# Even heads: key and query activated under one ScalarE table, both roots under the next, the query's constant inside the root

## What was changed

ScalarE's order in a head is new: the query's silu and square come ahead of the key's root, under the table that the key's silu uses; then one table load, the key's root, the two decay exponentials (in the other order) and the query's root. TensorE sums the query's squares between tiles 5 and 7 of unit 1, ahead of the key's product, and not behind it. The factor 128 ** -0.5 of the query goes into its root, as scale 128 and a bias of 128 times EPS, and VectorE's operation for `qT` has two inputs and one multiplication left.

```diff
@@ even_scalar
-            def inverse_root(name, bank, scale):
+            def inverse_root(name, bank, scale, e=0):
...
-                                                bias=eps[:, 0:1], scale=scale), name + "_ln")
+                                                bias=eps[:, e:e + 1], scale=scale), name + "_ln")
...
             e_act.done(nc.scalar.activation(sq[:, :], ks[:, :], ACT.Square), "k_sq")
-            load_table(LN_EXP)
             e_pool.wait(act, h, "df")
             e_act.done(nc.scalar.activation(dt_[:, :], dm[:, :], ACT.Relu, scale=-1.0), "dt_lo")
             e_act.wait(act, h, "dt_lo")
             e_act.done(nc.scalar.activation(dm[:, :], dm[:, :], ACT.Relu), "dm_lo")
             evacuate_conv(act, phase, i, 0, cbuf)
-            e_pe.wait(act, h, "l2k")
-            inverse_root("k", 0, 1.0)
-            e_act.wait(act, h, "dm_lo")
-            e_act.done(nc.scalar.activation(dm[:, :], dm[:, :], ACT.Exp, scale=-1.0), "dm")
             ahead(split_hi, act, phase, i, 2)
-            e_act.done(nc.scalar.activation(dt_[:, :], dt_[:, :], ACT.Exp, scale=-1.0), "dt")
-            load_table(SILU)
             e_dve.wait(act, h, "cq")
             e_act.done(nc.scalar.activation(qs[:, :], cs[:, :], ACT.Silu), "qs")
+            e_pe.wait(act, h, "l2k")
             e_act.wait(act, h, "qs")
             e_act.done(nc.scalar.activation(sq[:, :], qs[:, :], ACT.Square), "q_sq")
             load_table(LN_EXP)
+            inverse_root("k", 0, 1.0)
+            e_act.wait(act, h, "dm_lo")
+            e_act.done(nc.scalar.activation(dt_[:, :], dt_[:, :], ACT.Exp, scale=-1.0), "dt")
+            e_act.done(nc.scalar.activation(dm[:, :], dm[:, :], ACT.Exp, scale=-1.0), "dm")
             e_pe.wait(act, h, "l2q")
             e_dve.wait(act, h, "kT")
-            inverse_root("q", 2, 1.0)
+            inverse_root("q", 2, float(DN_D), 2)
             load_table(SILU)
@@ even_vector
-            step(nc.vector.scalar_tensor_tensor(out=qT[:, :], in0=qs[:, :], scalar=DN_D ** -0.5, in1=std[:, :],
-                                                op0=ALU.mult, op1=ALU.mult), "qT")
+            step(nc.vector.tensor_tensor(qT[:, :], qs[:, :], std[:, :], ALU.mult), "qT")
@@ even_tensor
             squares(0, "l2k")
-            U(1, 0, 6)
+            U(1, 0, 5)
+            e_act.wait(pe, h, "q_sq")
+            squares(2, "l2q")
+            U(1, 5, 7)
 
             e_dve.wait(pe, h, "kT")
             by_chunk(0, lambda c: at(kT, c), lambda c: at(kT, c))
             e_pe.done(mm(mx[0:TS, 1, 0:TS], kT[:, TP:T], kT[:, TP:T]), "kk")
-            e_act.wait(pe, h, "q_sq")
-            squares(2, "l2q")
-            U(1, 6, 8)
+            U(1, 7, 8)
             e_dve.wait(pe, h, "A")
```

More of the change, by code:

```diff
@@ L292 @@
 A_DVE = ("zero", "gate", "sum", "ad", "relu", "softplus", "neg", "g", "gc0", "gc")
-E_PE = ("rows", "l2k", "kk", "l2q", "tk", "kq", "P1", "P2", "Q2", "P4", "Q4", "P8", "Q8", "tv", "P16", "Q16",
+E_PE = ("rows", "l2k", "l2q", "kk", "tk", "kq", "P1", "P2", "Q2", "P4", "Q4", "P8", "Q8", "tv", "P16", "Q16",
         "P32", "Q32", "P64", "Q64",
@@ L296 @@
         "os", "onorm", "Ss")
-E_ACT = ("gr", "eg", "ks", "k_sq", "dt_lo", "dm_lo", "k_ln", "k_inv", "dm", "dt", "qs", "q_sq", "q_ln", "q_inv",
+E_ACT = ("gr", "eg", "ks", "k_sq", "dt_lo", "dm_lo", "qs", "q_sq", "k_ln", "k_inv", "dt", "dm", "q_ln", "q_inv",
          "p2", "p4", "p8", "vs", "p16", "p32", "p64", "yah", "uu0", "uu1", "uu2", "us_", "uu3", "o_sq", "o_ln", "o_inv", "ybh")
@@ L336, in build @@
         cols = sb(ctx, "cols", [ROWS_1 + ROWS_2])
-        eps = sb(ctx, "eps", [2])
+        eps = sb(ctx, "eps", [3])
         dtb, nega = sb(ctx, "dtb", [DN_H]), sb(ctx, "nega", [DN_H])
@@ L2139, in _ @@
             nc.vector.memset(eps[:, 0:1], EPS)
+            nc.vector.memset(eps[:, 2:3], EPS * DN_D)
             nc.vector.memset(eps[:, 1:2], GN_EPS).then_inc(s_eps, 1)
```

## The program it belongs to

```python
def l2norm(x):
    return x * lax.rsqrt(jnp.sum(x * x, axis=-1, keepdims=True) + EPS)

# even_mixer
qkv, conv_qkv_new = causal_dwconv(jnp.concatenate([q, k, v], axis=-1), conv_qkv_prev, conv_qkv_w)
qkv = jax.nn.silu(qkv.astype(F32))
q, k, v = jnp.split(qkv, 3, axis=-1)
q = l2norm(split_heads(q, DN_HEADS)) * (DN_HEAD_DIM ** -0.5)
k = l2norm(split_heads(k, DN_HEADS))
...
o, s_new = gated_delta_chunked(q, k, v, g, beta, delta_prev.astype(F32), DN_CHUNK)
```

## Where the time went without the edit

| | |
|---|---|
| time, median of 3 runs | 1825.43 us (1823.38 to 1825.53) |
| the profiled execution's own time | 1834.16 us |
| its span | 1832.4 us |
| TensorE matmul busy | 1761.0 us (96%) |
| VectorE busy | 1037.1 us (57%) |
| GpSimd busy | 992.4 us (54%) |
| ScalarE busy | 765.4 us (42%) |
| mean granted TensorE clock | 0.971 |
| normalised key `kT`, first head and fourth head | starts at 72.7 us and at 379.8 us |

### Its profile

How to read it: one execution, slowest core, us unless ns; L and a number is a source line. 1 busy time by engine, 2 the same in 40 slices (tenths; PEclk the granted TensorE clock), 3 DMA queues, 4 the chain that set the end, 5 groups by cost and what they waited for, 6 DMA issues and landing times.

```text
span 1832.4 us, 33269 instructions
## 1 busy us (share of the span) xinstructions
PE 1761.0 (96%) x12827; PEld 1698.9 (93%) x12827; DVE 1037.1 (57%) x1403; ACT 765.4 (42%) x1218; POOL 992.4 (54%) x1119
## 2 busy tenths in 40 slices
PE   8999999998899999999999999999997999999997
PEld 6898898987899999999999999999997999999996
DVE  3445454455874585575463454455357764774764
ACT  4625234252654354254333244233336552552451
POOL 3434435353887587584433443343345985785762
PEclk8899998998999999999999999999998999999998
DMA  5113131222133224223341442343242232233221
GB/s 156 47 35 82 34 82 34 70 58 60 40 96 108 64 87 118 68 78 84 110 117 55 130 122 66 101 133 94 73 134 77 81 104 81 71 104 92 81 81 52
DMA packets 254342, 154.03 MB, mean 84 GB/s; under 512 B 5136, under 2 KB 246549, under 8 KB 254240
## 3 DMA queue, kind: packets, MB, share of 16 engines
q1 hardware_dynamic: 239888, 140.25, 26.7%
q10 hardware_dynamic: 14352, 12.39, 2.1%
HBM read 138.26 MB, written 14.36 MB: 83 GB/s over the span
## 4 chain that ended last, share of the span: by engine, by line
PE 32%; issue 17%; POOL 14%; DVE 10%; DMA 4%; ACT 2%; POOLq 0%; DVEq 0%; ACTq 0%; SPq 0%
PE acc L561 19%; POOL ring_lo L553 8%; PE acc L904 7%; DVE w_sum L1189 4%; POOL ring_lo L797 3%; PE mx L904 3%; DMA raw<-in_ffn_w_up 2%; DMA raw<-in_ffn_w_gate 1%; DVE raw L1189 1%; PE mx L2208 1%; POOL t_lo L1124 1%; DVE ring_lo L792 1%; POOL ring_lo L1681 1%; PE mx L1559 0%; DVE h_raw L1264 0%
## 5 line engine op out<-in xcount | busy, mean ns | idle before, releaser
L553 POOL TENSOR_TENSOR ring_lo<-raw,ring_hi 128x256 fp32r<-128x256 f32 x372 | 291.5, 814 | 417.9 <-ACT ring_hi L545 417.9
L797 POOL TENSOR_TENSOR ring_lo<-raw,ring_hi 128x256 fp32r<-128x256 f32 (+1 forms) x432 | 396.7, 943 | 123.3 <-ACT ring_hi L784 121.8
L561 PE MATMUL acc<-xn_hi,ring_hi 128*128 128x288 f32 x1328 | 311.7, 317 | 9.1 <-DVE x L1275 2.6
L561 PE MATMUL acc<-xn_hi,ring_lo 128*128 128x288 f32 x1328 | 291.3, 302 | 0.0
L561 PE MATMUL acc<-xn_lo,ring_hi 128*128 128x288 f32 x1328 | 290.2, 301 | 0.0
L784 ACT ACTIVATE ring_hi<-raw 128x512 fp32r<-128x512 f32 (+1 forms) x272 | 164.4, 613 | 210.9 <-PE acc L561 127.8
L561 PEld LDWEIGHTS acc<-xn_hi,ring_hi 128*128 128x128 f32 x1328 | 218.0, 194 | 25.0 <-issue 11.8
L561 PEld LDWEIGHTS acc<-xn_hi,ring_lo 128*128 128x128 f32 x1328 | 220.3, 194 | 0.0
L561 PEld LDWEIGHTS acc<-xn_lo,ring_hi 128*128 128x128 f32 x1328 | 219.1, 193 | 0.0
L797 POOL TENSOR_TENSOR ring_lo<-w_sum,ring_hi 128x256 fp32r<-128x256 f32 x160 | 149.1, 952 | 66.6 <-ACT ring_hi L784 66.6
L545 ACT ACTIVATE ring_hi<-raw 128x1024 fp32r<-128x1024 f32 x101 | 106.3, 1055 | 165.2 <-PE acc L561 164.6
(11 more groups left out here) (384 smaller groups left out, 3943.9 us busy)
## 6 DMA issues: line engine op xcount, KB each, us to landing
raw<-in_odd_w_in SPq DMA_DIRECT2D x48, 512.0 KB, 3.9
raw<-in_ffn_w_gate SPq DMA_DIRECT2D x44, 512.0 KB, 3.8
raw<-in_ffn_w_up SPq DMA_DIRECT2D x44, 512.0 KB, 3.8
raw<-in_ffn_w_down SPq DMA_DIRECT2D x32, 512.0 KB, 4.0
raw<-in_even_w_in SPq DMA_DIRECT2D x29, 512.0 KB, 4.1
r_s<-in_state_ret SPq DMA_DIRECT2D x8, 1024.0 KB, 5.6
raw<-in_odd_w_out SPq DMA_DIRECT2D x16, 512.0 KB, 3.7
out<-r_s ACTq DMA_DIRECT2D x8, 1024.0 KB, 4.5
```

The lines of the kernel that those rows point to most:

```text
L553: ins = nc.gpsimd.tensor_tensor(w_lo[:, d, piece], raw[:, s, piece], w_hi[:, d, piece].bitcast(F32), ALU.subtract)
L561: ins = nc.tensor.matmul(out, w, mv[:, tokens], start=first and n == 0, stop=last and n == 2)
L797: ins = nc.gpsimd.tensor_tensor(ring_lo[:, r, piece], src[:, piece], ring_hi[:, r, piece].bitcast(F32), ALU.subtract)
```

## On the chip

Slower: a run takes 1.4% more time than it did.

The changed kernel takes 1853.88 us (median of 4 runs, 1849.60 to 1854.98), against 1825.48 us for the kernel before (median of 4 runs, 1823.38 to 1836.72): a ratio of 1.0142, 95% interval 1.0110 to 1.0173. It is slower by 28 us. The loss lies in the even heads: the profiled execution (1853.02 us, span 1851.2 us) is 18.8 us longer in its span than the one before, and 18.1 us of that is there when the fourth even head ends. The ratios in this document are those on record with their intervals; they are not quotients of the medians, which lie up to 0.3% away.

What follows compares the result with a forecast made beforehand. No engine was taken as full: in even heads TensorE follows a chain through ScalarE and VectorE. Some 2 us a head, eight in four heads, taken as 7.4 for later masks, gave 1818 us, within 1810 to 1823.5.

Steps and rivals of the forecast that it cites:

- some 2 us in each of four heads: Even heads: two table loads fewer each gain some 2 us per head, eight in all, taken as 7.4.
- the plain product of 0.76 us ends at 182.6 instead of 184.65 us: Second head, query's scaling on VectorE: as a plain product it takes 0.76 us and ends at 182.6, not 184.65 us.
- the old product's 1.83 us: Query's scaling before the change: 1.83 us against 0.76 us for the key's same-sized product, gating next products until 184.65 us.
- the wait for the query's squares: TensorE, second head: the squares' wait of 1.86 us disappears, as they run near 176 us.
- TensorE waited 0.75 us for the key: Second head, new wait: TensorE, done near 178.6, waits about 0.9 us for the normalised key at 179.45.
- the chain up to the masked product: Second head: the key's product (1.31 us) and VectorE's masking after it end near 181.8 us.
- The other side: Strongest way to a slower kernel: only 1 us a head, giving 1829.5 us; chance of slower 0.08.
- later masks: GpSimd's masks start about 0.8 us later; in the slower case the key's 3.5 us delay paces the inverse through them.
- a new drop of TensorE's clock: Slower case: the new wait for the key lowers TensorE's clock as the old wait for the squares did.

## Afterwards

### Why the prediction was wrong

The forecast was 1818 us, 7.4 us faster, from some 2 us in each of four heads. Measured were 1853.88 us, 28 us slower.

- **The step that failed**: "the plain product of 0.76 us ends at 182.6 instead of 184.65 us". The product of query and root takes 7.69 us in three of four heads. That is the main cause of the slowdown: with the one addition that GpSimd waits for this product before its first mask, the kernel took 1825.52 us, a ratio to the kernel before of 1.0004, with everything else left as changed. The change moved the product from the tail of GpSimd's row of operations to its head. Both are released by the same masked product; in those three heads GpSimd was first by 0.04 to 0.05 us, and VectorE, which reads two SBUF tiles, got its turn only in the first gap of GpSimd's row, behind nine operations. In the fourth head VectorE was first, by 0.05 us, and the product took 0.76 us.
- **The price read from the profile before**: the old product's 1.83 us, against 0.76 us for the key's, was taken as the price of its form with the constant. It held a wait of about 1.1 us behind one GpSimd mask operation (182.77 to 184.03 us; the product ran from 182.82 to 184.65 us). The constant alone, in the old order, left a plain product of 1.83 us (median) and a time of 1824.79 us, ratio 1.0008 (0.9979 to 1.0037). The profile before held the sign: the same form on tiles of the same size, at the end of the head, takes 0.82 us:

```profile
L2116 DVE SCALAR_TENSOR_TENSOR yf<-oT,cols,std x4: 818/819/820, 145.6 to 449.8; 128x576 f32<-128x576 f32 x4
```

- **What was right**: the wait for the query's squares fell from 1.86 to 0.66 us, where none was forecast, and TensorE waited 0.75 us for the key, where 0.9 us was forecast; both TensorE's tiles and the key came about 1 us later than forecast. Eight table loads went.
- **What was mis-sized before the failing step**: the chain up to the masked product ended 17.1 us behind the head's first row copy, where the forecast had 15.5 (181.8 less 166.28). About 1.0 us of that is the query's convolution, beside a weight split that now starts earlier, and some 0.6 us the key's decay times beta: it took 1.57 us instead of 0.69 and ended at 186.97 us, 0.6 us behind the key's product, so that the masked product had to wait for it. Both are waits of VectorE behind GpSimd too, which a sum of undisturbed durations leaves out.
- **The other side was named wrongly**: the strongest way to a slower kernel was put on later masks and a new drop of TensorE's clock, 1829.5 us. The masks did start later, by 2.5 us (17.2 us behind the head's first row copy instead of 14.7) where 0.8 was forecast, but with the product put ahead of them by a wait they started later still and the loss was gone. It came from the product that they held up. At nearly the same granted clock (0.92 before, 0.91 after) TensorE was busy in the second head as long as before (79.92 and 79.85 us), so that the loss there is waiting.
- **From the wait to the whole**: in the profiled executions the first three heads became 6.2, 7.2 and 7.0 us longer and the fourth, where the product went first, 0.6 us shorter. The medians differ by 28 us, more than these 20: the profiled execution of the kernel before took 1834.16 us, 8.7 us above its median, with these heads at a granted clock of 0.91 to 0.92. With the old order and the constant alone moved, two such heads ran at 0.98 in one execution and took 81.39 and 80.30 us. The changed kernel's four runs all stayed at 0.969 to 0.974 over the span, against 0.973 to 0.984 in 25 runs of the kernel before. That its long wait keeps the changed kernel from the higher clock fits this, but no run separated it.
- **The gain itself**: it exists, but not in the changed kernel. The forecast let a product that ends some 2 us earlier shorten the head by as much. With the waits at the query's product and its convolution removed, the product ended 1.2 us earlier than before the change, but the start of the inverse, a few steps on, 0.5 us later: a 64x64 subtraction took 2.0 to 2.8 us there instead of 0.24, behind GpSimd once more. That kernel took 1824.14 us, ratio 0.9978 (0.9951 to 1.0005). The wait at the key's decay had only moved to its 64x64 part (1.58 us instead of 0.21) and still cost the chain some 0.8 us. With GpSimd's key products moved as well, the subtraction took 1.1 to 1.4 us, the inverse started 0.9 us earlier than before the change, and the kernel took 1819.17 us, ratio 0.9959 (0.9939 to 0.9980). That this 0.4% is the size that was forecast is in part luck: 0.9 us a head is not 2 us, and about half of the 6.8 us between the medians goes with a granted clock that fell in fewer runs.

### What to carry to other kernels

Before an operation of VectorE with two SBUF inputs is moved, look at what GpSimd runs at the new place: a row of operations without a wait between them can cost it the whole row, and who starts first may be a matter of 0.04 us. Fix such an order with a wait rather than leave it to a race. When the same form on the same shape has two durations in a profile, the longer one may hold a wait, as the 1.83 us did here, which a change of the form does not save.

### What the runs showed of the hardware

In these traces VectorE and GpSimd hold each other up for whole operations. VectorE's 128x512 product from two SBUF tiles takes 0.69 us alone and 1.57 us beside a GpSimd product of 1.26 us, ending 0.55 us behind it; a product of the same size that reads one input from PSUM kept its 0.69 us beside GpSimd's split operations (186.40 us in the kernel before). The Trainium skill, page "SBUF — State Buffer", section "Who interferes with whom", states that a VectorE instruction with two SBUF inputs contends with a GpSimd instruction that reads SBUF. By the same page of the Trainium skill, section "Summary: rules for kernel authors", the one that issues second is blocked until the first has finished. The trace agrees for one operation of each (1.57 against 0.69 us, and 0.89 against 0.31 us the other way round).

For a row of operations it does not: a waiting operation of VectorE can be passed over by those that follow in GpSimd's row, here for 7.69 us, over nine operations, until one of GpSimd's had to wait for the one before it. It isn't always so: in the second head the query's convolution, issued 0.01 us behind the first of four split operations, ended after 1.27 us, and GpSimd's four took 3.25 us instead of 2.75. Why VectorE got in there and not elsewhere stays open.

TensorE's granted clock differs from head to head and run to run, and the heads' lengths go with it. The windows view of two heads of one execution, in the old order with the constant alone moved (the column behind POOL is the granted clock):

```profile
core 0: us, PE busy (x) PEld busy (x) DVE busy (x) ACT busy (x) POOL busy (x), PEclk, DMA share, GB/s
163.76:244.06 80.30, 75.81 (x558) 70.78 (x559) 39.82 (x77) 34.64 (x53) 36.08 (x42) 0.98 0.19 52
262.30:346.53 84.23, 80.00 (x558) 74.57 (x559) 39.53 (x76) 34.63 (x53) 35.79 (x42) 0.92 0.18 50
```

and of the same two heads in the changed kernel:

```profile
170.83:262.14 91.31, 79.85 (x558) 74.08 (x559) 47.25 (x77) 31.96 (x51) 36.66 (x42) 0.91 0.17 46
280.38:371.52 91.14, 79.68 (x558) 73.93 (x559) 47.27 (x76) 31.96 (x51) 36.66 (x42) 0.91 0.17 46
```

Equal work takes 80.30 us at 0.98 and 84.23 us at 0.92. The kernel before spread from 1818.38 us (0.982) to 1837.50 us (0.973) in 25 runs on one chip, so an effect of a few microseconds is read from marks inside a head and from many runs, not from one execution's span.
